# A gated delta block on eight cores: solve and recurrence four slots later, one projection half spread over seven slots, convolutions in halves

## The chip, the cores and the metric

One Trainium2 chip, all 8 cores, one launch. Each core has the sequence up to its own 128 tokens (moved so that its own tokens stand last in a frame of 1024) and all weights; nothing passes between the cores. The metric is the device time in microseconds (us) of the slowest core. Engines: PE = TensorE, DVE = VectorE, ACT = ScalarE, POOL = GpSimd, SP = SyncE, which issues the DMAs.

## What the kernel must compute

The block merges a gated delta rule (8 heads, width 128, chunks of 64 in the reference, of 128 tokens in the kernel) with a sparse attention; the change touches the delta rule alone.

```python
qkv = causal_dwconv_silu(jnp.concatenate([qa, ka, va], axis=-1), conv_w[l])   # 4 taps
qa = l2norm(qa...) * GDN_DK ** -0.5 ; ka = l2norm(ka...) ; beta = sigmoid(ba)
a_mat = jnp.where(strict, jnp.einsum('bhnid,bhnjd->bhnij', kb, k) * gamma, 0.0)
sol = lax.linalg.triangular_solve(a_mat + eye, rhs, left_side=True, lower=True)
def step(S, xs):                      # one chunk after the other
    v_new = u_n - w_n @ S
    o = qg_n @ S + attn_n @ v_new
    S = S * exp(dl_n) + kd_n.T @ v_new
```

## The kernel before

The program has four phases: a front (norm, modulation, index scores), the sparse attention, the delta rule (`phase_delta`, 406 of 686 us), and a merge. Inside a phase each engine runs a list of its own, written out by a loop over *slots*; the engines meet at semaphores only, and each engine issues strictly in its written order. So an instruction that waits holds up all that its engine has behind it.

**Slots of the delta phase.** A head has 24 slots (`SLOTS`), head h begins at slot 24h, and `u = slot - 24h` runs up to 101, so up to five heads are at different stages in one slot. I call `slot % 24` the offset. PE works in pairs of slots (L1741 and below): first the weight projection of both slots, then `fill`, then one recurrence step for each running head, then the rest by u.

**Projection** (`project`, L1543). k, v and q of a head are pieces m = 3h, 3h+1, 3h+2, each 1024 tokens in halves of 512 (q: only the last 132 tokens). In each slot two of eight 128-row blocks are multiplied, three f16 products each (`three`, L111). By offset: k half 0 in 0 to 3, half 1 in 4 to 7; v in 8 to 11 and 12 to 15; 16 to 19 nothing; q in 20 to 23. Halves 0 and 1 go to PSUM banks 0 and 1. ACT evicts each (`evict`, L1200: a copy into `raw` at L1221, or L1218 for q, and a scaled copy at L1225) in the last slot of its group, DVE adds the other three taps (`convolve`, L1331, three instructions over 1024 columns at L1340: k at offsets 8, 9, 10, v at 17, 19, 22, q at 23, 24, 25), and ACT applies SiLU (`smooth`, L1227) at u = 11, 24, 26.

**Weights.** SP loads piece m (`load`, L1095) at offsets 6, 14 and 22; ACT casts it (`cast`, L1265) at offsets 4, 12 and 20; the low part (`rest`, L1085) is made one slot later, by POOL for k and by DVE for v and q.

**Fill.** Beside heads 0 to 3, PE multiplies one 512-column piece of the output gates (`fill`, L1697; eight f32 products of 512 columns at L1712, offsets 14 to 21, in bank 0). Its weights come through a ring of four buffers of 1 MB. At `OUT` = offset 22, ACT evicts it with a function that needs a table load (L1321), SP loads the next two ring buffers, and PE waits for that eviction (`filled`, L1069) before the first k product of the next head.

**System and solve.** At u = 12 PE multiplies k by itself (`products`, L1564), DVE makes norms and the lower triangular system (`lengths` L1343, `scales` L1365, `system` L1376, u = 12 to 15), SP sends its diagonal blocks through DRAM (`diagonal`, L1102), POOL inverts them (`substitute`, L1144; `base_ok`), and DVE spreads the result at u = 31 (`expand`, L1403). The inverse is then doubled in three rounds on PE (`middle16` to `outer64`, u = 34 to 44, two slots apart), with DVE or ACT work between two of them: `x16` L1505 at u = 35, `flip32` L1492 and L1439 at 36, `x32` copies by ACT L1288 at 38, `flip64` L1480 and L1439 at 40, `x64` by ACT L1284 at 42, `values` L1401 at 42 and 43, the last corner L1473 and `keys` L1362 at 44 and 45.

**Recurrence** (`recur`, L1650; `step_of`, L1038). From u = 44 (`FIRST`; odd heads two slots later) a head makes 24 steps, one each two slots: PE, then DVE `residual` L1445, PE, ACT `normal` L1253, PE, DVE `advance` L1454. Two heads run beside each other. After slot 192 there is no projection left: heads 5 to 7 end their recurrence, DVE makes the last head's substitution itself (`last_base`, L1422), PE makes the last gate pieces and begins the output product (`meet`).

Of the kernel before, what the change touches and what calls it, by code (L numbers as in the profile page):

```python
# [24 lines left out]
T = 1024  # L25
# [950 lines left out]
def phase_delta(nc, g):  # L976
# [6 lines left out]
    with ExitStack() as ctx:  # L983
# [53 lines left out]

        def step_of(h, u):  # L1038

            e = u - FIRST - 2 * (h % 2)  # L1040
            return e // 2 if e >= 0 and e % 2 == 0 and e // 2 < 3 * NT else None

        def before(h, each):

            return h // 2 * each

# [10 lines left out]
        OUT = [START[n] + 8 for n in range(len(FILL))]  # L1057
        STEP = {START[n] + k: (n, k) for n in range(BESIDE) for k in range(KD)}
# [3 lines left out]
        FILL_BANK = [0 if n < BESIDE else (n - BESIDE) % 2 for n in range(len(FILL))]  # L1062
# [4 lines left out]
        NORM = SLOTS * (EARLY - 1) + FIRST + 2 + 6 * NT + 4  # L1067
# [130 lines left out]
        def _(act):  # L1198
            def evict(h, j):
# [17 lines left out]
                if nn == 2:  # L1217
                    nc.scalar.copy(raw[:, m % 2, PAD:PAD + QW], bank(1)[:, 0:QW]).then_inc(raw_ok, 1)  # L1218
                    y, came = qy[:, h % 3], bank(1)[:, PAD:QW]
                else:  # L1220
                    nc.scalar.copy(raw[:, m % 2, PAD + half * BANK:PAD + (half + 1) * BANK], bank(j % 2)).then_inc(raw_ok, 1)  # L1221
                    cols = slice(half * BANK, (half + 1) * BANK)
                    y, came = (ky[:, h % 4, cols], vy[:, h % 2, cols])[nn], bank(j % 2)
# [3 lines left out]
            def smooth(h, nn):  # L1227
                y = (ky[:, h % 4], vy[:, h % 2], qy[:, h % 3])[nn]
                act.wait_ge(conv, 9 * h + 3 * nn + 3)
# [41 lines left out]
            for slot in range(END):  # L1271
# [7 lines left out]
                for h in heads(slot):  # L1279
                    u = slot - SLOTS * h  # L1280
                    if u == 42:
# [3 lines left out]
                    if u == 38:  # L1285
# [38 lines left out]
        def _(dve):  # L1324
# [5 lines left out]
            def convolve(h, nn, j):  # L1330
                m = 3 * h + nn  # L1331
                tap = h + 24 * j + 8 * ORDER[nn]
                dve.wait_ge(raw_ok, 2 * (6 * h + 2 * nn + 2))
                if j:
                    dve.wait_ge(conv, 3 * m + j)
# [124 lines left out]
            for slot in range(END):  # L1460
# [7 lines left out]
                for h in heads(slot):  # L1468
                    u = slot - SLOTS * h
                    if u == 44:  # L1470
# [3 lines left out]
                    if u in (42, 43):  # L1474
                        values(h, u - 42)
                    if u == 40:
# [10 lines left out]
                    if u == 36:  # L1487
# [12 lines left out]
                    if u == 35:  # L1500
# [7 lines left out]
                    if u == (33 if h in (0, H - 1) else 31):  # L1508
# [10 lines left out]
                    if u in (44, 45):  # L1519
                        keys(h, u - 44)  # L1520
                    if u in (8, 9, 10):
                        convolve(h, 0, u - 8)
                    if u in (17, 19, 22):
                        convolve(h, 1, (17, 19, 22).index(u))
                    if u in (23, 24, 25):
                        convolve(h, 2, u - 23)
# [9 lines left out]
                if slot % 8 == 5 and 3 <= slot // 8 + 2 < PIECES and not by_pool(slot // 8 + 2):  # L1536
                    rest(nc.vector, dve, slot // 8 + 2)

        @block.tensor
        def _(pe):  # L1540
            mm = nc.tensor.matmul

            def project(slot):  # L1543
                m, half, quarter = slot // 8, slot // 4 % 2, slot % 4
                if m >= PIECES:
                    return
                n = 2 * m + half
                if m % 3 == 2 and half == 0:
                    return
                if quarter == 0:  # L1550
                    pe.wait_ge(w_ready, m + 1)
                    if n >= 2:
                        pe.wait_ge(raw_ok, 2 * (n - 1))
                    if m % 3 == 0 and 1 <= m // 3 <= BESIDE:
                        filled(pe, m // 3 - 1)
                cols = slice(T - QW, T) if m % 3 == 2 else slice(half * BANK, (half + 1) * BANK)
                for k in (2 * quarter, 2 * quarter + 1):
                    last = three(nc.tensor, bank(half)[:, 0:cols.stop - cols.start], w_hi[:, m % 3, k], w_lo[:, m % 3, k],
                                 g.h_hi[:, k, cols], g.h_lo[:, k, cols], k == 0, k == KD - 1)
                if quarter == 3:  # L1560
                    last.then_inc(proj, 2 if m % 3 == 2 else 1)
# [136 lines left out]
            def fill(slot):  # L1698
# [6 lines left out]
                n, k = STEP[slot]  # L1705
                if k == 0:

                    pe.wait_ge(raw_ok, 12 * n + 6)
                s = 2 * CHUNK[FILL[n]] + k // HALF_K
                if k % HALF_K == 0:  # L1710
                    half_here(pe, g, s)
                last = mm(bank(FILL_BANK[n]), g.h_own[:, k], g.ring[:, s % RING, k % HALF_K], start=(k == 0), stop=(k == KD - 1))  # L1712
                if k % HALF_K == HALF_K - 1:
                    last.then_inc(g.own_used, 1)
# [24 lines left out]
            for slot in range(0, END, 2):  # L1739
# [11 lines left out]
                for h in heads(slot):  # L1751
                    u = slot - SLOTS * h
# [214 lines left out]
```

## Time and profile before

| | us |
|---|---|
| median of 3 runs (range) | 688.48 (686.28 to 691.12) |
| the profiled execution | 688.3 |
| its span, slowest core (core 5 of 8) | 686.5 |
| the other cores | 674.9 to 686.2 |

The profile is of core 5. PE is busy 596.1 us (87%), DVE 412.0 (60%), ACT 276.1 (40%), POOL 177.1 (26%). On that core the first k product of the delta phase starts at 245.9 us, those of heads 1 to 7 at 278.6, 327.9, 374.1, 424.2, 466.4, 509.1 and 552.5, slot 192 starts at 594.5, and the last step of the recurrence ends at 651.9; these are read off the timeline by counting the products of the written order. The bounds of the windows below are these times. "Idle before" in a row is the engine's idle time ahead of that group, with what ended it behind the arrow.

### The profile page before, as it was taken

What the parts mean: (1) busy time and instruction counts of PE and PEld (TensorE: products, weight loads), DVE (VectorE), ACT (ScalarE), POOL (GpSimd) and SP (SyncE); (2) the same over time, 40 slices, a digit from 0 to 9 for tenths busy, and PEclk for the clock granted to TensorE, in tenths of its full rate; (3) what the DMA queues carried; (4) which work ended last, traced back from release to release, by engine and by line L of the source; (5) the groups of instructions that cost most, each with busy time, mean ns of one, the idle gap of its engine ahead of it and who ended that gap; (6) DMA issues with size and microseconds to landing.
All of it is one profiled execution on the core that took longest, in us unless ns stands there. A gap on an engine that the chain in (4) does not pass through costs nothing. (4 is left out here: it accounts for less than half of the span.)

```text
span 686.5 us, 11437 instructions; the slowest of 8 cores (674.9 to 686.5 us)
## 1 busy us (share of the span) xinstructions
PE 596.1 (87%) x4438; PEld 372.8 (54%) x4438; DVE 412.0 (60%) x899; ACT 276.1 (40%) x460; POOL 177.1 (26%) x273
## 2 busy tenths in 40 slices
PE   0599789899999889979898998999989899787875
PEld 0356338754678535445465565576665666556432
DVE  2456689999444016466476466684884957865222
ACT  3445423493343006342543453555443563523110
POOL 0100100372220022534823434244245341001000
PEclk9969899999999999989998999999999999989989
DMA  8989335438300250533624316225122230260350
GB/s 231 292 288 295 140 122 193 180 125 301 128 32 2 82 199 32 136 118 95 211 63 102 148 64 134 114 65 125 30 82 79 66 95 1 68 243 1 123 214 31
DMA packets 29734, 86.72 MB, mean 126 GB/s; under 512 B 11656, under 2 KB 13168, under 8 KB 23408
## 3 DMA queue, kind: packets, MB, share of 16 engines
q1 hardware_dynamic: 29680, 85.99, 39.2%
q8 instruction: 35, 0.57, 0.4%
q14 instruction: 19, 0.16, 0.1%
HBM read 84.88 MB, written 1.09 MB: 125 GB/s over the span
## 5 line engine op out<-in xcount | busy, mean ns | idle before, releaser
L113 PE MATMUL ps<-g_h_hi,g_w_hi 128*128 128x512 f16 (+2 forms) x368 | 131.8, 365 | 12.3 <-ACT g_late L1321 7.4
L115 PE MATMUL ps<-g_h_hi,g_w_lo 128*128 128x512 f16 (+2 forms) x368 | 131.9, 365 | 0.0
L114 PE MATMUL ps<-g_h_lo,g_w_hi 128*128 128x512 f16 (+2 forms) x368 | 131.9, 365 | 0.0
L113 PEld LDWEIGHTS ps<-g_h_hi,g_w_hi 128*128 128x128 f16 (+1 forms) x368 | 37.5, 102 | 46.8 <-issue 11.4
L1253 ACT ACTIVATE c_n_sb<-ps,c_s_neg 128x128 f32<-128x128 f32 x56 | 20.6, 367 | 94.4 <-PE ps L1659 84.1
L115 PEld LDWEIGHTS ps<-g_h_hi,g_w_lo 128*128 128x128 bf16 (+1 forms) x368 | 37.3, 101 | 38.3 <-issue 4.8
L1156 POOL TENSOR_TENSOR c_base<-g_late,c_base 128x120 f32<-128x120 f32 (+14 forms) x105 | 38.4, 366 | 70.4 <-DMA g_late<-diagonal_blocks 61.4
L114 PEld LDWEIGHTS ps<-g_h_lo,g_w_hi 128*128 128x128 f16 (+1 forms) x368 | 37.4, 102 | 32.1 <-issue 5.3
L1158 POOL TENSOR_TENSOR c_base<-c_base 128x120 f32<-128x120 f32 (+14 forms) x105 | 39.6, 377 | 8.2
L1445 DVE SCALAR_TENSOR_TENSOR c_r_sb<-ps,g_decays,c_vs 128x128 f32<-128x128 f32 x56 | 19.4, 347 | 35.1 <-PE ps L1654 35.0
L1090 POOL TENSOR_TENSOR g_w_lo<-g_w,g_w_hi 128x1024 bf16<-128x1024 f32 x7 | 14.9, 2128 | 92.5 <-ACT g_w_hi L1269 92.5
L1340 DVE SCALAR_TENSOR_TENSOR c_ky<-c_raw,g_cols,c_ky 128x1024 f32<-128x1024 f32 x24 | 30.7, 1280 | 13.2 <-ACT c_ky L1225 12.2
L1090 DVE TENSOR_TENSOR g_w_lo<-g_w,g_w_hi 128x1024 bf16<-128x1024 f32 x14 | 17.2, 1226 | 28.1 <-ACT g_w_hi L1269 28.1
L1340 DVE SCALAR_TENSOR_TENSOR c_vy<-c_raw,g_cols,c_vy 128x1024 f32<-128x1024 f32 x24 | 32.9, 1369 | 0.3
L1454 DVE SCALAR_TENSOR_TENSOR c_state<-c_state,g_decays,ps 128x128 f32<-128x128 f32 x48 | 16.5, 343 | 25.6 <-PE ps L1678 25.3
L1659 PE MATMUL ps<-c_r_sb,c_t 128*128 128x128 f32 x112 | 23.9, 296 | 8.8 <-DVE c_r_sb L1445 8.8
L1221 ACT COPY c_raw<-ps 128x512 f32<-128x512 f32 x32 | 18.5, 577 | 30.7 <-PE ps L115 30.5
L1712 PE MATMUL ps<-g_ring,g_h_own 128*128 128x512 f32 x64 | 30.6, 605 | 0.0
L1166 POOL TENSOR_TENSOR g_late<-g_late,g_csum 128x1024 f32<-128x1024 f32 x8 | 15.3, 1911 | 59.0 <-DMA g_late<-cumulative_sums 59.0
L1654 PE MATMUL ps<-c_state,c_ky 128*128 128x128 f32 x112 | 22.8, 286 | 6.1 <-DVE c_state L1454 6.1
L121 PE MATMUL ps<-g_late,g_const 128*8 128x128 f32 x48 | 7.2, 320 | 23.9 <-DVE g_late L445 23.9
L156 PE MATMUL ps<-g_ring,g_h_own 128*128 128x512 f32 x64 | 27.8, 592 | 0.0
(306 smaller groups left out, 1315.4 us busy)
## 6 DMA issues: line engine op xcount, KB each, us to landing
g_ring<-in_w_own SPq DMA_DIRECT2D x38, 1024.0 KB, 7.6
g_w<-in_w_kv SPq DMA_DIRECT2D x24, 512.0 KB, 9.2
a_ada<-in_w_mod SPq DMA_DIRECT2D x8, 1024.0 KB, 8.8
g_late<-diagonal_blocks SPq DMA_DIRECT2D x32, 256.0 KB
a_xt<-in_xt_dram SPq DMA_DIRECT2D x8, 512.0 KB, 11.1
g_late<-cumulative_sums SPq DMA_DIRECT2D x8, 512.0 KB, 4.3
g_w<-in_w_latent SPq DMA_DIRECT2D x1, 1024.0 KB, 14.8
b_uk<-in_uk_dram SPq DMA_DIRECT2D x1, 1024.0 KB, 8.2
```

The lines of the kernel that those rows point to most:

```text
L113: pe.matmul(out, a_hi, b_hi, start=first, stop=False)
L114: pe.matmul(out, a_hi, b_lo, start=False, stop=False)
L115: return pe.matmul(out, a_lo, b_hi, start=False, stop=last)
L156: last = nc.tensor.matmul(out, rows(half * HALF_K + k), g.ring[:, s % RING, k], start=(half == 0 and k == 0), stop=(half == 1 and k == HAL ...
L1090: ops.tensor_tensor(w_lo[:, m % 3], w32[:, m % 2], w_hi[:, m % 3], ALU.subtract).then_inc(w_ready, 1)
L1156: nc.gpsimd.tensor_tensor(part, table[:, j, :, j + 1:BASE], tc[:, :, j:j + 1].broadcast_to([P, NT, left]), ALU.mult).then_inc(sub, 1)
L1158: nc.gpsimd.tensor_tensor(tc[:, :, j + 1:BASE], tc[:, :, j + 1:BASE], part, ALU.subtract).then_inc(sub, 1)
L1253: nc.scalar.activation(n_sb[:, c], at(6 + c, 1), ACT.Copy, scale=(s_neg if i else s_pos)[:, i, h:h + 1]).then_inc(n_ok[c], 1)
L1340: nc.vector.scalar_tensor_tensor(out=y, in0=came, scalar=taps[:, tap:tap + 1], in1=y, op0=ALU.mult, op1=ALU.add).then_inc(conv, 1)
L1654: mm(at(6 + c, 0), ky[:, h % 4, tok], state[:, c], start=True, stop=True).then_inc(ks[c], 1)
L1659: last = mm(at(6 + c, 1), t2[:, h % 3, i], r_sb[:, c], start=True, stop=True)
L1712: last = mm(bank(FILL_BANK[n]), g.h_own[:, k], g.ring[:, s % RING, k % HALF_K], start=(k == 0), stop=(k == KD - 1))
```

## The change

Five edits, all in `phase_delta`.

1. `later(h)` (4 slots, 2 for the last head) is taken off u for `expand`, the three rounds, `values`, `keys` and the recurrence; `scores`, `square_q`, `products`, `system` and `substitute` stay.
2. v's second half is multiplied in one quarter each at offsets 12, 14, 16, 18; q in two slots, 21 and 22. Its bank now alternates with the head (`bank_of`). ACT's evictions are at offsets 3, 7, 11, 19, 23.
3. The fill is moved to offsets 13 to 18 (1, 1, 2, 1, 2, 1 products) into the bank of v's first half, and `OUT` to offset 19. PE waits for v's first eviction before it and for the fill's eviction before the first q product (offset 21) of the same head.
4. Each k and v convolution is two times three instructions over 512 columns: k at 4, 5, 6 and 8, 9, 10, v at 17, 18, 19 and 21, 22, 23, q at 24, 25, 26. SiLU of v and q at u = 25 and 28.
5. DVE's `rest` of v moves from offset 21 to offset 2 of the head that uses it.

```diff
+        def later(h):
+            return 4 if h + 1 < H else 2
         def step_of(h, u):
-            e = u - FIRST - 2 * (h % 2)
+            e = u - FIRST - later(h) - 2 * (h % 2)
+        PROJECT = {4 * j + q: [(j, q)] for j in range(3) for q in range(4)}
+        PROJECT.update({12 + 2 * q: [(3, q)] for q in range(4)})
+        PROJECT.update({21 + half: [(5, 2 * half), (5, 2 * half + 1)] for half in range(2)})
+        EVICT = {3: 0, 7: 1, 11: 2, 19: 3, 23: 5}
+        def bank_of(h, j):
+            return (5 * h + min(j, 4)) % 2
+        def evicted(h, j):
+            return 12 * h + (2, 4, 6, 10, 10, 12)[j]
...
-        OUT = [START[n] + 8 for n in range(len(FILL))]
-        STEP = {START[n] + k: (n, k) for n in range(BESIDE) for k in range(KD)}
+        OUT = [START[n] + (5 if n < BESIDE else 8) for n in range(len(FILL))]
+        BESIDES = {0: [0], 1: [1], 2: [2, 3], 3: [4], 4: [5, 6], 5: [7]}
+        STEP = {START[n] - 1 + d: (n, ks) for n in range(BESIDE) for d, ks in BESIDES.items()}
...
-        FILL_BANK = [0 if n < BESIDE else (n - BESIDE) % 2 for n in range(len(FILL))]
+        FILL_BANK = [bank_of(n, 2) if n < BESIDE else (n - BESIDE) % 2 for n in range(len(FILL))]
...
-        NORM = SLOTS * (EARLY - 1) + FIRST + 2 + 6 * NT + 4
+        NORM = SLOTS * (EARLY - 1) + FIRST + later(EARLY - 1) + 2 + 6 * NT + 4
...
+                    v = u - later(h)
-                    if u == 38:
+                    if v == 38:
                         act.wait_ge(xm, 3 * h + 2)
...
-                    if u in (11, 24, 26):
-                        smooth(h, (11, 24, 26).index(u))
-                    if u % 4 == 3 and u < SLOTS:
-                        evict(h, u // 4)
+                    if u in (11, 25, 28):
+                        smooth(h, (11, 25, 28).index(u))
+                    if u in EVICT:
+                        evict(h, EVICT[u])
...
-                dve.wait_ge(raw_ok, 2 * (6 * h + 2 * nn + 2))
+                dve.wait_ge(raw_ok, evicted(h, 5 if nn == 2 else 2 * nn + half))
...
-                    y, came = (ky[:, h % 4], vy[:, h % 2])[nn], raw[:, m % 2, PAD - 3 + j:PAD - 3 + j + T]
+                    y, came = (ky[:, h % 4, cols], vy[:, h % 2, cols])[nn], raw[:, m % 2, PAD - 3 + j + half * BANK:PAD - 3 + j + (half + 1) * BANK]
...
-                    if u == (33 if h in (0, H - 1) else 31):
+                    if v == (33 if h in (0, H - 1) else 31):
                         expand(h)
...
-                if slot % 8 == 5 and 3 <= slot // 8 + 2 < PIECES and not by_pool(slot // 8 + 2):
-                    rest(nc.vector, dve, slot // 8 + 2)
+                if slot % SLOTS in (2, 5) and 3 <= (slot - 3) // 8 + 2 < PIECES:
+                    rest(nc.vector, dve, (slot - 3) // 8 + 2)
...
+                for j, quarter in PROJECT.get(slot % SLOTS, []):
+                    if quarter == 0:
+                        pe.wait_ge(w_ready, m + 1)
+                        if j >= 2:
+                            pe.wait_ge(raw_ok, evicted(h, j - 2 if j < 5 else 2))
+                        elif h:
+                            pe.wait_ge(raw_ok, evicted(h - 1, (3, 5)[j]))
+                        if j == 5 and h < BESIDE:
+                            filled(pe, h)
...
+                n, ks = STEP[slot]
+                if ks[0] == 0:
+                    pe.wait_ge(raw_ok, evicted(n, 2))
```

## Rows read from the trace of the kernel before

**Rows 1.** Windows, heads 1, 3, 4, 5, 7, then the rest: busy, PEclk.

```profile
278.60:327.90 49.30, 42.87 (x332) 23.58 (x333) 27.21 (x62) 19.43 (x31) 20.60 (x36) 0.93 0.44 130
374.10:424.20 50.10, 47.64 (x379) 29.98 (x380) 30.43 (x76) 22.10 (x41) 19.73 (x37) 0.94 0.37 111
424.20:466.40 42.20, 41.08 (x363) 27.72 (x364) 27.48 (x73) 19.74 (x35) 16.61 (x32) 0.92 0.34 103
466.40:509.10 42.70, 38.97 (x365) 25.90 (x363) 31.03 (x75) 20.07 (x37) 17.86 (x34) 1.00 0.30 77
552.50:594.50 42.00, 38.78 (x365) 25.86 (x363) 30.00 (x78) 18.99 (x38) 10.23 (x30) 1.00 0.16 40
594.50:651.90 57.40, 45.84 (x362) 29.54 (x362) 29.76 (x95) 18.20 (x44) 3.28 (x2) 0.94 0.39 129
```

**Rows 2.** Windows: first slots of head 2 (two rows), last half of head 5.

```profile
327.90:332.40 4.50, 4.50 (x15) 2.00 (x15) 0.82 (x2) 4.12 (x6) 3.73 (x10) 0.62 1.02 284
332.40:335.20 2.80, 2.80 (x16) 1.48 (x14) 0.99 (x3) 0.32 (x2) 2.19 (x8) 1.00 1.01 405
487.10:509.10 22.00, 18.95 (x237) 14.52 (x234) 20.36 (x55) 10.44 (x18) 7.61 (x4) 1.00 0.20 52
```

**Rows 3.** Lines of PE, delta phase: xcount, busy us, mean ns, idle before.

```profile
L1712 PE MATMUL ps<-g_ring,g_h_own 128*128 128x512 f32 x64 | 30.6, 605 | 0.0
...
L1569 PE MATMUL ps<-c_ky 128*128 128x128 f32 x128 | 16.3, 281 | 0.0
...
L1638 PE MATMUL ps<-c_corner,c_a_t 64*64 64x64 f32 x128 | 9.7, 229 | 1.5 <-DVE c_corner L1439 1.4
...
L1609 PE MATMUL ps<-g_late,c_a_t 64*64 64x32 f32 x256 | 9.0, 220 | 0.0
...
L1625 PE MATMUL ps<-c_flip,c_a_t 32*32 32x32 f32 x256 | 5.5, 192 | 0.4 <-DVE c_flip L1439 0.4
```

**Rows 4.** Waits: us in total, times, longest us.

```profile
DVE g_late L1412 <- POOLq L1161: 8.5, 4, 3.2
...
PE ps L113 <- ACT g_late L1321: 7.4, 3, 2.5
```

**Rows 5.** Timeline of PE where head 4 begins: start us, us.

```profile
424.18 0.41 PE L113 MATMUL ps<-g_h_hi,g_w_hi 128*128 128x512 f16 x1 [2.46 <-ACT g_late L1321]
```

**Rows 6.** Timeline of ACT ahead of that product.

```profile
422.14 1.28 ACT L1321 ACT_TABLE_LOAD   x1
423.43 0.60 ACT L1321 ACTIVATE g_late<-ps 128x512 f32<-128x512 f32 x1
```

**Rows 7.** Lines of DVE in the delta phase.

```profile
L1340 DVE SCALAR_TENSOR_TENSOR c_ky<-c_raw,g_cols,c_ky 128x1024 f32<-128x1024 f32 x24 | 30.7, 1280 | 13.2 <-ACT c_ky L1225 12.2
...
L1340 DVE SCALAR_TENSOR_TENSOR c_qy<-c_raw,g_cols,c_qy 128x128 f32<-128x128 f32 x24 | 8.7, 363 | 0.8
L1369 DVE TENSOR_SCALAR c_sse<-c_ssk 128x8 f32<-128x8 f32 x8 | 7.2, 900 | 0.3
```

**Rows 8.** Lines of ACT in the delta phase.

```profile
L1221 ACT COPY c_raw<-ps 128x512 f32<-128x512 f32 x32 | 18.5, 577 | 30.7 <-PE ps L115 30.5
...
L1225 ACT ACTIVATE c_vy<-ps,g_cols 128x512 f32<-128x512 f32 x16 | 11.1, 693 | 0.0
...
L1230 ACT ACTIVATE c_ky<-c_ky 128x1024 f32<-128x1024 f32 x8 | 8.5, 1057 | 23.7 <-DVE c_ky L1340 23.7
...
L1288 ACT COPY c_x<-ps 32x256 f32<-32x256 f32 x8 | 2.9, 363 | 28.1 <-PE ps L1625 28.1
```

**Rows 9.** Timeline of SP between heads 0 and 1.

```profile
282.53 0.99 SPq L1100 DMA_DIRECT2D g_w<-in_w_kv  x1
283.56 3.53 SPq L138 DMA_DIRECT2D g_ring<-in_w_own  x2
```

**Rows 10.** Timeline of ACT in head 1, offset 4.

```profile
294.43 1.05 ACT L1269 CAST g_w_hi<-g_w 128x1024 f16<-128x1024 f32 x1 [9.23 <-DMA g_w<-in_w_kv]
```

**Rows 11.** Timeline of DVE: the last head's inverse is spread.

```profile
610.35 1.22 DVE L1419 TENSOR_TENSOR c_t<-c_base,g_const 128x1024 f32<-128x1024 f32 x1
```

More of the change, by code:

```diff
@@ L1469, in _ @@
                     u = slot - SLOTS * h
-                    if u == 44:
+                    v = u - later(h)
+                    if v == 44:
                         dve.wait_ge(tx, 3 * h + 3)
@@ L1518, in _ @@
                         scales(h)
-                    if u in (44, 45):
-                        keys(h, u - 44)
+                    if v in (44, 45):
+                        keys(h, v - 44)
+                    if u in (4, 5, 6):
+                        convolve(h, 0, 0, u - 4)
                     if u in (8, 9, 10):
[L1522 to L1526, printed above, removed]
+                        convolve(h, 0, 1, u - 8)
+                    if u in (17, 18, 19):
+                        convolve(h, 1, 0, u - 17)
+                    if u in (21, 22, 23):
+                        convolve(h, 1, 1, u - 21)
+                    if u in (24, 25, 26):
+                        convolve(h, 2, 0, u - 24)
                 if slot in LAST_BASE:
@@ L1543, in project @@
             def project(slot):
-                m, half, quarter = slot // 8, slot // 4 % 2, slot % 4
-                if m >= PIECES:
+                h = slot // SLOTS
+                if h >= H:
                     return
[L1547 to L1561, printed above, removed]
+                for j, quarter in PROJECT.get(slot % SLOTS, []):
+                    nn, half = divmod(j, 2)
+                    m = 3 * h + nn
+                    if quarter == 0:
[6 more added lines that the diff above has]
+                            filled(pe, h)
+                    cols = slice(T - QW, T) if nn == 2 else slice(half * BANK, (half + 1) * BANK)
+                    for k in (2 * quarter, 2 * quarter + 1):
+                        last = three(nc.tensor, bank(bank_of(h, j))[:, 0:cols.stop - cols.start], w_hi[:, nn, k], w_lo[:, nn, k],
+                                     g.h_hi[:, k, cols], g.h_lo[:, k, cols], k == 0, k == KD - 1)
+                    if quarter == 3:
+                        last.then_inc(proj, 2 if nn == 2 else 1)
             def products(h, half):
@@ L1704, in fill @@
                     return
[L1705 to L1714, printed above, removed]
+                n, ks = STEP[slot]
+                if ks[0] == 0:
+                    pe.wait_ge(raw_ok, evicted(n, 2))
+                for k in ks:
+                    s = 2 * CHUNK[FILL[n]] + k // HALF_K
+                    if k % HALF_K == 0:
+                        half_here(pe, g, s)
+                    last = mm(bank(FILL_BANK[n]), g.h_own[:, k], g.ring[:, s % RING, k % HALF_K], start=(k == 0), stop=(k == KD - 1))
+                    if k % HALF_K == HALF_K - 1:
+                        last.then_inc(g.own_used, 1)
             def turn_outputs():
@@ L1752, in _ @@
                     u = slot - SLOTS * h
+                    v = u - later(h)
                     for half in range(HALVES):
-                        if u == 44:
+                        if v == 44:
                             turn_k(h, half)
-                        if u == 42:
+                        if v == 42:
                             turn_v(h, half)
```

43 lines of the change are left out of this document (23 added, 20 removed).

## The prediction

> **What bounds the kernel now.** I read the windows first, cut at the heads' starts [rows 1]. Heads 4 to 7, which have no fill, take 42.0 to 43.4 us (170.3 us for the four), with PE busy for 38.8 to 41.1 of them. A window of a head's first slots [rows 2], the second row, gives PE's prices: twelve 512-column products and one f32 product take 2.80 us at full clock, so 0.215 and 0.22 us. From these a head's work on PE is: 96 wide products 20.6, q's 24 short ones by their columns 1.4, 33 f32 products (8 `products`, 24 of the recurrence, 1 `scores`) 7.3, 16 transposes at 0.11 1.8, and the solve, whose three kinds of group, counted from first start to next start, take 1.05, 0.62 and 1.07 (their rows, divided by 8 heads, are 1.13, 0.69 and 1.21 with the drain of the last product [rows 3]), twice each, 5.5. Sum 36.6 us. So 42.6 - 36.6 = 6.0 us of a head is time in which PE has nothing it may do.
>
> Where it stands shows in two more places. In the second half of head 5 VectorE is busy for 20.36 of 22.00 us and PE for 18.95, in the third row [rows 2]: there VectorE sets the pace, since v's projection is over at offset 15 and PE has only short work that waits for VectorE. And VectorE sat idle four times, 8.5 us in all, for POOL's inverse before `expand` [rows 4]. Heads 1 to 3 are bound elsewhere: PE waits 2.46 us for the eviction of the fill before a head's first product, three times [rows 4, 5], because ACT needs a table load of 1.28 and the function of 0.60 [rows 6]. Each is followed by a fall of the granted clock to 1.2 GHz: the same twelve products and one then took 4.50 us at a mean grant of 0.62, 1.7 more [rows 2].
>
> **Edits 1 and 4, heads 4 to 7.** I lay the new order out by pairs of slots for one head without fill, zero where PE begins offset 10. PE: 3.0 (offset 10), 3.5 (12: a quarter 1.3, two steps 0.44, `products` 1.8), 2.8 (14, with `middle16`), 2.8 (16, `outer16`), 2.4 (18, `middle32`), 1.8 (20), 3.1 (22, transposes of v and `middle64`): 19.4. VectorE: a half convolution is taken as 0.76 us, on the line through 363 ns for 128 and 1280 ns for 1024 columns [rows 7]; 12 of them cost 9.1 where 6 whole ones cost 7.7 to 8.0, so VectorE gets 1.2 us more per head (bounds: 0 if only columns counted, 3.6 if each half kept 0.36 of its own on top of half of the whole). With the rows of the other steps: offset 10 attention, last quarter of k and `expand` 3.2; 12 `lengths` 2.1 and `scales` 0.8; 14 `system` 2.1 and x16 0.9; 16 the corner and flip32 1.75 and a half of v's tap 0.76; 18 two more 1.5; 20 flip64 2.2 and one 0.76; 22 `values` and two 2.9; and two recurrence operations of 0.3 in one pair of three, one in the others. That is 22 to 23 us against PE's 19.4. Following both lists: k's last tap ends at 4.5, SiLU (1.06 [rows 8]) at 5.7, so `products` wait 0.95; x16 is done at 13.1, and `outer16` waits 1.05; flip32 at 16.2, 0.35; flip64 at 21.6, 0.85; PE reaches the next head at 22.7 instead of 19.4. At offsets 0 to 8 PE has 17.3 us and VectorE 11, so the lag is made good. A head is then 40.0 us. POOL's inverse is due 25 us after `system`, at 39, and `expand` asks for it at 44: that wait goes. Before, the four heads took 170.3, of which 1.7 is the fall of the clock behind the third fill: 168.6. New 160.0: **-8.6 us**. Bounds: -22 (bare work, 146.4) to +2 (each wait twice as long, one fall a head). `scales` alone can move it: its mean is 0.9 us [rows 7], yet its single executions are 0.17 to 2.1.
>
> **Edit 3, the fill.** Two waits are new. First: the fill's first product now stands at offset 13 behind one quarter, not behind two, and asks for v's first eviction. ACT makes that after k's SiLU, so it ends at 5.7 + 0.58 + 0.69 less the overlap of the two [rows 8], at 6.8; PE is there at 4.3: 2.5 us. Behind it in PE's list stand the recurrence and `products`, so it replaces their 0.95. Second: the q product at offset 21 asks for the fill's eviction. On ACT that stands behind the x32 copies, which wait for `middle32`, the last thing PE does at offset 18, and behind the eviction of v's second half. So from the end of `middle32`: two copies 0.85, eviction 1.15, table load 1.3, function 0.6, PE again: 4.0 us, in which PE has nothing, in heads 1 to 3; in head 0, with no `middle32`, 2.4. The old wait at the next head's start (2.46) goes. With fill PE has 26.3 us in offsets 10 to 22 (eight products of 0.86; 0.96 each in their row [rows 3]), so VectorE keeps up and only 0.35 is added: head 2 and 3 wait 6.85 each against 2.6 now: **+4.2 each, +8.4**. I count the falls of the clock as three before and three after. Bounds: +2 (ACT's copies and eviction already done) to +18 (a fall that lasts through the short products).
>
> **Edit 3, the DMAs.** SP is late: it issues q's weights and then two ring buffers at 282.5 to 287 [rows 9], held by the diagonal's transfers. With `OUT` at 19 the ring's 2 MB go first. ACT's cast in head 1 waited 9.23 us for these weights, until 294.4 [rows 10], PE behind it, while the head's transfers ran at up to about 400 GB/s (last column) [rows 2]. 2.1 MB at that rate is 5.2 us later; 0.7 of it is given back by an earlier `system` in head 0. PE passes this point at about 300 rather than 296, and head 0's 2.4 us lies under the same wait. Following PE, ACT and VectorE to slot 48, PE gets there at 331.4 against 327.9: **+3.5** (bounds 0 and 6: the weights as early as now, or all of 5.2 and the first wait of the fill as well). In the later heads this DMA arrives some 26 us after `system`, when PE is at offset 28 to 30, and only a cast stands behind it: nothing. About 2 us of work of heads 1 to 3 moves into the next head and takes off some 3 us at slot 96 that come back in the tail; I take 0.9 of it off here. Heads 0 to 3: 3.5 + 8.4 - 0.9 = **+11**, and I take **+9**, as some of head 3's 1.6 us of small waits lie under the new ones.
>
> **Edits 2 and 5.** The projections' counts are the same, and no bank is asked for before ACT is done with it. v's `rest` is needed by offset 8 and made at 2. SP's load of the next k weights then waits for it, some 7 us, and nothing needs them before offset 12. Both 0.
>
> **The tail.** Its 57.4 us (last row) [rows 1] begin at slot 192. There VectorE will be 2.9 us behind, and the last corner, `keys` and q's taps (3 us) now stand behind that point, ahead of its 15-step substitution, on which `expand` of the last head waits. Now `expand` ends 17.0 us after slot 192 [rows 11]; new at 19.9, and `middle16` one pair later. From there both have the same 29 pairs. **+3.6** (0, if the ring's arrival holds it as before, to 6).
>
> **Sum.** On the profiled execution of 688.3 us (span 686.5 and 1.8 around it): +9 - 8.6 + 3.6 = +4.0: 692.3. The median is 688.48, so I say **692.5 us**.
>
> **The rivals.**
> *VectorE keeps up (faster).* If the half convolutions let the recurrence slip between them, heads 4 to 7 come near PE's bare 36.6 us: 168.6 - 146.4 = 22 gained. For it: VectorE is busy for only 27 to 31 us of a head's 42 [rows 1]. Against: 22 us of work in offsets 10 to 22. All of it: +9 - 22 + 3.6, 679; half and a shorter wait for the fill: 681. Chance 0.23.
> *The clock falls in the fill heads (slower).* The 4.0 us wait is longer than the 2.46 that already ended at 1.2 GHz, and behind it stand 5 us of short products, where now the wide ones of the next head follow. If that stretch runs at 1.2 GHz, it costs up to 5.2 instead of 1.7 in heads 1 to 3, 10 in all, and the 2.5 us wait another 1.7 in two heads: 692.3 + 10 + 3.4 = 706. It decides from 1 us more per head. For it: a gap of 2.46 us already ended at 0.62 [rows 2, 5]. Against: the grant may be back before the short ones. Chance 0.31. The Trainium skill, TensorE: Matmul & The Clock Gate, section "Why this matters for your kernels", says to leave no long idle gaps between bursts of matmuls, as the clock goes back to half; the trace agrees, with 0.62 behind a gap of 2.46 us. By that rule both new waits would fall, and the sum would be this rival's 706; by the count of such waits before, three for three [rows 4], it is 692.
> *The change does not take the POOL wait away.* The diagonal's transfers come earlier only if `system` does; then 4 us of slack are lost, and the 8.5 us stay [rows 4]: 697. Chance 0.05, within the slower case.
>
> **How the numbers follow.** Likeliest is my sum, no change that can be told: 0.41 (its own range 682 to 695). Faster 0.23; slower, with the POOL case, 0.36. About 1% is what a measurement of this kernel tells from no change: 681.6 and 695.4. The range takes in the faster rival's 679 with some room and most of the slower one: 677 to 706.
>
> **What would show it.** Right: heads 4 to 7 at 40 us with VectorE near its limit in offsets 10 to 22; no wait of PE at a head's first product, but three of about 4 us at the first q product, put down to L1321's function; waits of 2 to 3 us before the fill's first product in heads 2 and 3; ACT's cast in head 1 waiting to about 299; the last `expand` about 20 us after slot 192. Wrong: heads 4 to 7 at 37 or at 42; a wait at q under 2 us; PEclk low through the ends of heads 1 to 3.

## The result, and the profile after

The changed kernel takes 704.22 us (median of 4 runs, 702.61 to 705.56); its ratio to the kernel before is 1.0225, 95% interval 1.0173 to 1.0278. It is slower by 2.2%. The number forecast was 692.5 and the likeliest case "no change"; 704 lies in the range, on the side of the rival in which the clock falls. The profiled execution took 705.56, its span 703.8 on core 2, 17.3 more than before.

The windows of that core, cut at the heads' starts as before (us; busy us and instructions of PE, PEld, DVE, ACT, POOL; PEclk; DMA share; GB/s), heads 1 to 5, 7 and the rest:

```profile
279.70:336.60 56.90, 44.59 (x309) 24.46 (x307) 27.81 (x61) 18.35 (x27) 18.71 (x37) 0.84 0.37 108
336.60:388.60 52.00, 45.80 (x354) 29.43 (x352) 32.11 (x74) 20.28 (x32) 26.44 (x46) 0.90 0.44 121
388.60:441.00 52.40, 46.42 (x379) 30.47 (x378) 30.65 (x80) 21.90 (x37) 17.13 (x34) 0.93 0.35 104
441.00:481.80 40.80, 38.16 (x364) 26.01 (x364) 31.95 (x82) 20.32 (x37) 12.81 (x22) 1.00 0.29 96
481.80:522.30 40.50, 38.04 (x364) 25.93 (x364) 32.33 (x82) 20.21 (x37) 20.28 (x34) 1.00 0.30 80
...
563.40:602.10 38.70, 37.91 (x365) 25.95 (x363) 30.57 (x83) 18.34 (x35) 13.17 (x30) 1.00 0.14 36
602.10:669.40 67.30, 56.51 (x392) 38.66 (x391) 33.61 (x104) 19.88 (x49) 3.27 (x2) 0.82 0.33 110
```

Against [rows 1]: heads 4 to 7 are shorter (161.1 us against 170.3), with PE at full clock throughout; head 1 is 7.6 longer and the tail 9.9, both with the granted clock at 0.82 to 0.84 where it was 0.93 and 0.94. Over all of heads 0 to 3 this core lost 19.2 us, so the difference is +19.2 - 9.2 + 9.9 - 2.6, the last for what lies around the phase.

The two waits that were forecast are there, in the list of waits (us in total, times, longest us):

```profile
PE ps L113 <- ACT g_late L1344: 14.5, 4, 4.0
...
PE ps L1743 <- ACT c_vy L1247: 4.1, 2, 2.2
```

The first is the q product's: 2.41 us in head 0 and 4.04 in each of heads 1 to 3. The timeline of ACT ahead of it in head 2 shows what it is made of, and PE's row below it that PE stood all that time; the last row is the window behind it (columns as above):

```profile
377.50 0.36 ACT L1311 COPY c_x<-ps 32x256 f32<-32x256 f32 x1 [9.05 <-PE ps L1656]
377.88 0.36 ACT L1312 COPY c_x<-ps 32x256 f32<-32x256 f32 x1
378.26 0.59 ACT L1243 COPY c_raw<-ps 128x512 f32<-128x512 f32 x1
378.75 0.69 ACT L1247 ACTIVATE c_vy<-ps,g_cols 128x512 f32<-128x512 f32 x1
379.46 1.28 ACT L1344 ACT_TABLE_LOAD   x1
380.75 0.60 ACT L1344 ACTIVATE g_late<-ps 128x512 f32<-128x512 f32 x1
```
```profile
381.49 0.27 PE L113 MATMUL ps<-g_h_hi,g_w_hi 128*128 128x132 f16 x1 [4.04 <-ACT g_late L1344]
```
```profile
381.40:388.60 7.20, 7.11 (x84) 6.63 (x84) 3.89 (x9) 1.30 (x2) 5.15 (x13) 0.62 1.08 211
```

From the wait to the next head's start the clock is granted at 0.62 in the mean: three quarters of this time, in which q's short products and the solve stand, pass at 1.2 GHz. Counted on all eight cores: behind the 32 q waits the clock fell 32 times, behind 19 waits of more than 1.5 us for the fill's bank 7 times, all in head 2, and the longest of them, 2.72 us, was not among the seven. Behind the old wait at a head's first product [rows 4, 5] it had fallen 16 times of 24: three of three on the core that the prediction read, fewer on the others.

The order of DMAs and the tail, on ACT and DVE:

```profile
299.04 1.04 ACT L1291 CAST g_w_hi<-g_w 128x1024 f16<-128x1024 f32 x1 [11.90 <-DMA g_w<-in_w_kv]
```
```profile
622.11 1.22 DVE L1443 TENSOR_TENSOR c_t<-c_base,g_const 128x1024 f32<-128x1024 f32 x1
```

The cast waits to 299.0 (294.4 before [rows 10]). PE's wait before `scores` of head 0, which stands behind that cast, is 6.8 us on this core (3.9 on the profiled core before) and 1.5 to 7.1 over the eight:

```profile
PE ps L1630 <- ACT c_q_junk L1264: 6.8, 1, 6.8
```

The last inverse is spread 21.3 us after slot 192, which starts at 602.05 (17.0 before [rows 11]). POOL's inverse, which DVE waited for four times [rows 4], has no row among the waits any more. Windows behind the last solve show where the tail goes:

```profile
626.00:632.00 6.00, 4.58 (x79) 4.09 (x80) 4.09 (x11) 2.06 (x5) 0.00 (x0) 0.77 0.01 3
632.00:638.00 6.00, 6.00 (x36) 5.42 (x34) 2.69 (x6) 1.21 (x4) 0.00 (x0) 0.50 0.00 0
638.00:644.00 6.00, 4.11 (x30) 3.47 (x28) 2.22 (x6) 1.66 (x5) 1.51 (x1) 0.78 0.00 0
644.00:650.00 6.00, 5.93 (x24) 4.75 (x24) 3.15 (x11) 1.54 (x4) 1.76 (x2) 0.52 0.00 0
```

PE looks busy here, but the mean grant of the four is 0.64: in 17 of these 24 us its clock is at 1.2 GHz.

Which core is the slowest changes from run to run, so the experiments are read by the median over the cores. For each core the three stretches are cut by counting products, and the time at 1.2 GHz in each is added up from the granted clock:

| kernel | heads 0-3 | heads 4-7 | tail | of it at 1.2 GHz |
|---|---|---|---|---|
| before | 175.2 | 169.8 | 57.5 | 10.9, 15.1, 6.8 |
| changed | 192.6 | 160.1 | 65.6 | 30.7, 0.0, 23.9 |
| e1_out_first | 181.7 | 162.6 | 64.5 | 17.0, 6.8, 17.1 |
| e2_keep_clock | 187.6 | 160.6 | 66.9 | 13.7, 1.7, 23.9 |
| e3_ring_late | 187.3 | 160.8 | 64.4 | 30.7, 1.7, 17.1 |
| e4_old_fill | 179.6 | 170.5 | 64.6 | 17.2, 25.5, 20.5 |
| e5_later0 | 192.2 | 170.5 | 55.5 | 29.0, 10.2, 3.4 |
| e6_tail_clock | 191.9 | 160.7 | 62.8 | 30.7, 1.7, 6.8 |
| e7_whole | 197.7 | 156.3 | 65.6 | 35.8, 0.0, 20.5 |
| e8_three | 168.3 | 162.4 | 67.1 | 8.5, 5.1, 23.9 |
| e9_two | 177.9 | 162.4 | 66.5 | 17.1, 6.8, 23.9 |
| e10_last_heads | 167.0 | 167.9 | 59.9 | 6.8, 5.1, 13.7 |
| e11_whole_late | 168.3 | 156.2 | 66.1 | 8.5, 0.0, 22.2 |
| e12_gates_late | 168.3 | 156.2 | 65.2 | 10.2, 0.0, 18.8 |

In some executions part of the cores ran at a lower clock than otherwise: the table leaves these cores out (of e5 and e12 it has cores 0 to 3, of e6 cores 0, 1, 4 and 5, of e1 all but core 2), the medians of times below leave such executions out, and where few times were left they stand without a ratio.

### The profile page after: what moved, and what is told of

Read it like the earlier page. It is cut to its first block and busy times, and to the rows that moved or that the text cites. A ratio compares the mean times of both kernels' runs of the same rounds, so it can differ in the third digit from the quotient of the medians.

```text
span 703.8 us, 11517 instructions; the slowest of 8 cores (690.0 to 703.8 us)
## 1 busy us (share of the span) xinstructions
PE 604.2 (86%) x4438; PEld 383.6 (55%) x4438; DVE 430.0 (61%) x947; ACT 276.5 (39%) x460; POOL 182.0 (26%) x273
## 5 line engine op out<-in xcount | busy, mean ns | idle before, releaser
L113 PE MATMUL ps<-g_h_hi,g_w_hi 128*128 128x512 f16 (+2 forms) x368 | 134.5, 369 | 19.4 <-ACT g_late L1344 14.5
L114 PE MATMUL ps<-g_h_lo,g_w_hi 128*128 128x512 f16 (+2 forms) x368 | 134.0, 368 | 0.0
L115 PE MATMUL ps<-g_h_hi,g_w_lo 128*128 128x512 f16 (+2 forms) x368 | 133.7, 367 | 0.0
L1178 POOL TENSOR_TENSOR c_base<-g_late,c_base 128x120 f32<-128x120 f32 (+14 forms) x105 | 43.7, 416 | 76.4 <-DMA g_late<-diagonal_blocks 67.3
L1275 ACT ACTIVATE c_n_sb<-ps,c_s_neg 128x128 f32<-128x128 f32 x56 | 20.5, 367 | 101.8 <-PE ps L1690 88.7
L1364 DVE SCALAR_TENSOR_TENSOR c_ky<-c_raw,g_cols,c_ky 128x512 f32<-128x512 f32 x48 | 39.6, 828 | 14.0 <-ACT c_ky L1247 12.0
L1364 DVE SCALAR_TENSOR_TENSOR c_vy<-c_raw,g_cols,c_vy 128x512 f32<-128x512 f32 x48 | 42.4, 884 | 2.5 <-ACT c_vy L1247 0.8
L1690 PEld LDWEIGHTS ps<-c_r_sb,c_t 128*128 128x128 f32 x112 | 19.9, 207 | 15.6 <-DVE c_r_sb L1469 11.0
L1685 PEld LDWEIGHTS ps<-c_state,c_ky 128*128 128x128 f32 x112 | 20.7, 212 | 13.9 <-DVE c_state L1478 5.3
```

What stands on the lines that cost most here:

```text
L113: pe.matmul(out, a_hi, b_hi, start=first, stop=False)
L114: pe.matmul(out, a_hi, b_lo, start=False, stop=False)
L115: return pe.matmul(out, a_lo, b_hi, start=False, stop=last)
L1178: nc.gpsimd.tensor_tensor(part, table[:, j, :, j + 1:BASE], tc[:, :, j:j + 1].broadcast_to([P, NT, left]), ALU.mult).then_inc(sub, 1)
L1275: nc.scalar.activation(n_sb[:, c], at(6 + c, 1), ACT.Copy, scale=(s_neg if i else s_pos)[:, i, h:h + 1]).then_inc(n_ok[c], 1)
L1364: nc.vector.scalar_tensor_tensor(out=y, in0=came, scalar=taps[:, tap:tap + 1], in1=y, op0=ALU.mult, op1=ALU.add).then_inc(conv, 1)
```

## The experiments

The theory to test: the mechanisms were as forecast, and the time that the forecast lacks is the granted clock, which falls behind the new waits and in the tail. The rivals: the waits alone, the DMAs, the lag of VectorE.

**e1_out_first.** ScalarE's order alone:

```diff
             for slot in range(END):
+                if slot + 1 in OUT[:BESIDE]:
+                    finish(OUT.index(slot + 1))
                 for h in heads(slot):
...
-                if slot in OUT:
+                if slot in OUT[BESIDE:]:
```

> Only ScalarE's order is changed: beside heads 0 to 3 the fill's function (table load 1.28 us, function 0.60) goes ahead of all that ScalarE has in offset 18, so ahead of the x32 copies and of the eviction of v's second half. If the q wait (2.41 and three times 4.04 us) and the fall of the clock behind it are what heads 0 to 3 lose, the wait shrinks to under 1 us in heads 1 to 3 and to about 1.9 in head 0, the falls at offset 18 to 21 (277.7, 380.1, 431.3 us on core 2) go, and heads 1 to 3 take 3 (wait alone) to 6 us (wait and clock) less each: 704.2 - 10 to 18 = 686 to 694. If only the wait costs and the clock falls anyway at the next wait, 692 to 695. If the DMAs or VectorE bound heads 0 to 3, the time moves by under 4 us.

Measured: 694.85 us, ratio to the kernel before 1.0099 (1.0067 to 1.0131), as all ratios here. Heads 0 to 3 give 10.9 us back, the q wait is 0.8 at most, and behind none of the 32 does the clock fall. What seems to limit the gain is the next wait: on core 3 `scores` of head 0 now waits 8.4 us (3.7 with the change alone) for what ACT does behind its late cast, and in that wait the clock still falls.

```profile
PE ps L1634 <- ACT c_q_junk L1264: 8.4, 1, 8.4
...
PE ps L113 <- ACT g_late L1300: 0.9, 2, 0.8
```

So the first theory holds for the q wait and its falls; the time lies just outside its 686 to 694 and in the 692 to 695 of the second case, in which the next wait brings a fall.

**e2_keep_clock.** The wait stays, but TensorE does something in it:

```diff
                         if j == 5 and h < BESIDE:
+                            pe.wait_ge(at_ok, NT * (h + 1))
+                            for _ in range(16 if h else 9):
+                                mm(bank(4), w_hi[:, 2, 0], g.h_hi[:, 0, 0:BANK], start=True, stop=True)
                             filled(pe, h)
```

> Ahead of the q wait TensorE gets 16 (head 0: 9) wide f16 products into a bank that nobody reads, extra work that lies in the wait. Every wait of the kernel stays, only the idle time at this place goes. If the fall of the clock behind this wait is the dearer half, the granted clock stays at 2.4 GHz through the ends of heads 0 to 3 (no falls at offsets 18 to 21), the heads get 1.7 to 3.4 us shorter each, and the time is 704.2 - 6 to 12 = 692 to 698. If the clock costs nothing here because TensorE waits for others anyway, the time stays within 2 us of 704. If the products come too late and delay q, it is 706 or more.

Measured: 699.28 us, ratio 1.0117 (1.0021 to 1.0212). Heads 0 to 3: 187.6, the time at 1.2 GHz in them 13.7 instead of 30.7. The window from offset 18 of head 2 to offset 0 of head 3, on core 0, is at full clock:

```profile
369.00:382.10 13.10, 12.33 (x135) 8.61 (x134) 6.77 (x14) 8.27 (x12) 8.43 (x22) 1.00 0.87 233
```

So the clock at this place is worth 5.0 us (192.6 - 187.6), with the time of the wait kept. The other 5.9 of e1's 10.9 I put down to the wait itself; that is an estimate, as e1 also delays ScalarE's other work.

**e3_ring_late.** SP's order alone (`slot in RINGS`, with `RINGS = [START[n] + 8 ...]`, in place of `slot in OUT`).

> SP issues the two ring buffers at offset 22 again, behind q's weights, and ScalarE's eviction of the fill stays at offset 19. If the order of the DMAs costs what I worked out, ScalarE's cast in head 1 waits for its weights until about 294 rather than 299 us on the slowest core, and head 1, 50.2 to 56.9 us over the cores, is nearer 50 on all of them: 704.2 - 3.5 to 6 = 698 to 701. If the arrival is a matter of which cores get the memory first, and not of the order, the cores with 6.8 to 7.1 us of wait before `scores` of head 0 stay, and the time stays within 2 us of 704.

Measured: 694.9 and 695.45 us. The cast in head 1 begins at 287.6 us on core 2 (299.0 with the change), but at 292.9 on core 3 (293.2). The wait before `scores` of head 0 is gone on six cores and 1.1 and 3.5 us on two. Head 1 is 47.8 in the median instead of 52.5, and heads 0 to 3 give 5.3 us back. The order is what costs, on some cores much and on some little; it costs more than the forecast's 3.5, and the time is below the 698 expected.

```profile
287.60 1.04 ACT L1292 CAST g_w_hi<-g_w 128x1024 f16<-128x1024 f32 x1 [2.03 <-DMA g_w<-in_w_kv]
```

**e4_old_fill.** Edits 2 and 3 undone (projection, eviction, banks, fill and `OUT` as before):

```diff
+        PROJECT = {4 * j + q: [(j, q)] for j in (0, 1, 2, 3, 5) for q in range(4)}
+        EVICT = {3: 0, 7: 1, 11: 2, 15: 3, 23: 5}
+        STEP = {START[n] + k: (n, [k]) for n in range(BESIDE) for k in range(KD)}
...
+                        if j == 0 and 1 <= h <= BESIDE:
+                            filled(pe, h - 1)
```

> Edits 2 and 3 are undone: projections, evictions, banks, fill and its function stand as before the change; the solve and recurrence stay four slots farther back, the convolutions in halves, v's `rest` at offset 2. If the loss sits in edit 3, heads 0 to 3 take about 178 us as before, heads 4 to 7 keep about 161 (170.3 before), and only the tail's loss of up to 10 us stays: 704.2 - 19 = 683 to 687. If the two waits only replaced what the later solve would lose anyway, heads 0 to 3 stay over 190 us: 695 or more. If the gain of heads 4 to 7 came from spreading v's second half (edit 2) and not from edits 1 and 4, they go back to 42 to 43 us each, and the time is 691 to 697.

Measured: 698.67 us, ratio 1.0104 (0.9994 to 1.0214): the third case for heads 4 to 7, with the first's heads 0 to 3 and tail, and a time above the third's 691 to 697. Heads 0 to 3 return to 179.6, but heads 4 to 7 to 170.5 as well. Without v's quarters nothing wide stands beside the solve at offsets 16 to 20: PE waits for DVE's `flip32` and `x16` (5.3 and 4.6 us on core 3, 1.2 and 1.6 with the change; its wait for the recurrence is not longer, 4.7 against 6.0), and 25.5 us of these heads run at 1.2 GHz. The waits of core 3, over its whole span:

```profile
PE ps L1653 <- DVE c_flip L1460: 5.3, 5, 1.2
PE ps L1687 <- DVE c_r_sb L1466: 4.7, 3, 2.6
PE ps L1646 <- DVE c_x L1527: 4.6, 5, 2.9
```

**e5_later0.** Edit 1 undone: `later(h)` returns 0.

> Edit 1 alone is undone: later(h) is 0, so the solve, the recurrence and the end of the list stand as before the change; projections, fill, convolutions and rest stay as in the changed kernel. With edits 2 and 3 undone heads 4 to 7 lost all of their gain (169 to 174 us for the four). If the gain is edit 2's alone, they stay at 160 to 164 here; if it takes edits 1 and 2 together, they go to 166 or more. The tail is 57 us again (mean of the cores 65.8 with the change) if its loss is edit 1's, and stays at 64 or more if it is the lag of VectorE that the moved taps bring. Heads 0 to 3 get shorter by 4 to 8 us, as the x32 copies no longer stand ahead of the fill's function. Sum by the first of each: 704.2 - 9 - 6 = 689; by the second of each: 700 or more.

Measured on cores 0 to 3, whose spans are 691.6 to 697.4: heads 4 to 7 170.5, the tail 55.5. So the gain of heads 4 to 7 takes edits 1 and 2 together, and the tail's loss is edit 1's. In the heads it is POOL's wait that edit 1 takes away: it is back at 13.2 us on core 0, once each in heads 5, 6 and 7, which take 42.9, 45.8 and 43.1, and head 4, which does not meet it, takes 38.8. Heads 0 to 3 did not get 4 to 8 us shorter, as expected, but stayed (192.2); why is open.

```profile
DVE g_late L1436 <- POOLq L1183: 13.2, 3, 5.0
```
```profile
431.50:470.30 38.80, 38.21 (x365) 25.77 (x363) 31.11 (x83) 20.12 (x37) 13.96 (x21) 1.00 0.25 89
470.30:513.20 42.90, 38.46 (x365) 25.74 (x363) 32.14 (x81) 20.09 (x37) 19.60 (x34) 1.00 0.27 76
513.20:559.00 45.80, 42.80 (x364) 29.48 (x362) 31.82 (x83) 20.23 (x37) 19.11 (x34) 0.89 0.25 72
...
602.10:657.60 55.50, 44.81 (x362) 29.05 (x362) 29.95 (x97) 18.03 (x43) 3.27 (x2) 0.97 0.38 130
```

**e6_tail_clock.** Extra products in the tail:

```diff
+                if slot in range(206, 224, 2):
+                    filled(pe, BESIDE)
+                    for _ in range(2):
+                        mm(bank(FILL_BANK[BESIDE]), w_hi[:, 2, 0], g.h_hi[:, 0, 0:BANK], start=True, stop=True)
```

> In the pairs 206 to 222, after the last projection, TensorE gets two wide f16 products each (18 in all, 0.215 us each at full clock, 3.9 in all) into a bank that nobody reads: extra work, nothing else is changed. If the tail's loss is the clock (17 to 27 us at 1.2 GHz after slot 192, 3.4 to 6.8 before the change), the falls behind slot 206 go, and the tail falls from 64 to 67 us to 58 to 62, the time to 698 to 700. If the tail is long because VectorE's chain and the recurrence are, the extra products only add: 704 to 708.

Measured: the tail takes 62.8 us instead of 65.6, with 6.8 us at 1.2 GHz instead of 23.9; the lowest time of the kernel is 701.15, between the two cases. On core 4:

```profile
595.10:657.90 62.80, 52.51 (x410) 33.88 (x409) 33.26 (x103) 19.70 (x49) 3.27 (x2) 0.95 0.34 116
```

The falls behind slot 206 are gone, and the tail is shorter by 2.8 us though it holds 3.9 more work: of its loss of 8.1 (65.6 - 57.5) the clock is 2.8 to 6.7 by this estimate, by how much of the added work lay in waits. The tail missed its window of 58 to 62 by little.

**e7_whole.** Edit 4 undone: k and v again by three instructions over 1024 columns, k at offsets 8 to 10, v at 21 to 23.

> Edit 4 alone is undone: the convolutions are three instructions over 1024 columns again, k at offsets 8 to 10, v at 21 to 23. A half took 0.83 (k) and 0.88 us (v), not the 0.76 that I worked with, so VectorE gets 12 x 0.86 - 6 x 1.28 = 2.6 us less to do in a head. If the halves cost more than they give, heads 4 to 7 stay at 160 or get shorter, and the time is 700 to 704. If they pay because k's and v's taps begin before the second half is there, SiLU of v and its transposes come late in the offsets 22 to 2, the heads get 0.5 to 2 us longer each, and the time is 707 to 715.

Measured: 703.25 us in its profiled execution. Heads 4 to 7 take 156.3, 3.8 less, and heads 0 to 3 197.7, 5.1 more: the halves cost in one half of the phase what they give in the other. On core 4 heads 4 to 6 all take the same:

```profile
440.00:479.00 39.00, 37.79 (x364) 25.92 (x362) 29.50 (x76) 20.20 (x37) 16.07 (x26) 1.00 0.29 98
479.00:518.00 39.00, 37.86 (x365) 25.92 (x364) 29.39 (x76) 20.16 (x37) 19.95 (x34) 1.00 0.30 84
518.00:557.00 39.00, 37.79 (x364) 25.94 (x364) 29.62 (x76) 20.27 (x37) 19.98 (x34) 1.00 0.32 84
```

**e8_three.** e1, e3 and, beside heads 0 to 3, the eviction of v's first half ahead of k's SiLU:

```diff
+                    early_evict = u == 11 and h < BESIDE
+                    if early_evict:
+                        evict(h, EVICT[u])
                     if u in (11, 25, 28):
                         smooth(h, (11, 25, 28).index(u))
-                    if u in EVICT:
+                    if u in EVICT and not early_evict:
```

> Three moves together, no work added or taken: the fill's function ahead of offset 18 on ScalarE, the ring buffers behind q's weights on SP, and beside heads 0 to 3 the eviction of v's first half ahead of k's SiLU. If the q wait, the order of the DMAs and the fill's first wait are all that heads 0 to 3 lost (mean of the cores 193.1 us, 175.2 before the change; the first alone gave 184.3, the second 187.8), they come to 174 to 179, heads 4 to 7 stay at 160 to 163, the tail stays at 64 to 67, and the time is 684 to 689. If the parts overlap (with the first gone, `scores` of head 0 waited 8.4 to 12.8 us for the same DMA), heads 0 to 3 stay at 182 to 186 and the time is 692 to 697.

Measured: 679.86 and 680.82 us (before, beside them: 686.51 and 687.74). Heads 0 to 3 take 168.3, less than before the change (175.2) and less than the first case said. VectorE's list is that of the changed kernel, so its lag is not what these heads had lost. Heads 2 and 3 on core 1, at full clock throughout:

```profile
327.60:369.70 42.10, 41.74 (x354) 25.92 (x353) 30.15 (x74) 20.19 (x32) 22.93 (x35) 1.00 0.47 135
369.70:414.50 44.80, 44.41 (x379) 28.57 (x377) 32.37 (x81) 21.69 (x37) 21.04 (x36) 1.00 0.43 127
```

**e9_two.** e8 without SP's part.

> The three moves without the one on SP: the ring's 2 MB go ahead of q's weights again, ScalarE's two reorderings stay. With all three heads 0 to 3 took 163 to 172 us (mean of the cores 168), with the fill's function moved alone 184. If the fill's first wait is what stood between these two (its fall of the clock, too), heads 0 to 3 take 168 to 174 here, and head 1 alone pays 3 to 6 us for the DMA: 684 to 689. If it was the order of the DMAs, they stay at 178 to 185: 692 to 697.

Measured: 691.80 us, ratio 1.0041 (0.9998 to 1.0084); heads 0 to 3 177.9 in the median and 179.8 in the mean of the cores, by which the two cases were put: the second case, with a time just below its 692. From e1 the fill's first wait is worth 3.8 (181.7 - 177.9), from here the order of the DMAs 9.6 (177.9 - 168.3), nearly twice its 5.3 alone: with the q wait gone, head 1 reaches its late weights earlier and waits longer for them (5.7 to 11.8 us before `scores`, 1.5 to 7.1 with the change).

**e10_last_heads.** e8 with `later(h)` = (4, 4, 4, 4, 4, 2, 2, 0)[h].

> The three moves, and later(h) is 4 for heads 0 to 4, 2 for heads 5 and 6, 0 for head 7. With later(h) = 0 everywhere the tail took 55.5 us, with 4 and 2 at the end 64 to 67. If the last head's own lateness makes the tail, it comes to 56 to 59 here and the time to 672 to 676; heads 6 and 7 give back 1 to 3 us. If it is heads 5 and 6, whose recurrence still stands two slots later beside it, the tail stays at 61 or more: 678 to 682.

Measured: 680.66 us, ratio 0.9873 (0.9824 to 0.9921). Against e8 the tail falls by 7.2 to 59.9, between the two cases, and heads 4 to 7 give back 5.5, more than the 1 to 3 expected, with POOL's wait back (4.0 us on core 3). The time is the second case's: what the tail gained the heads lost.

**e11_whole_late.** e8 with whole convolutions from head 4 on, halves in heads 0 to 3.

> The three moves, and from head 4 on the convolutions are three instructions over 1024 columns again, in heads 0 to 3 halves as in the change. If the price of the halves (12 x 0.86 against 6 x 1.28 us of VectorE in a head) is what keeps heads 4 to 7 over 39 us, they take 156 to 157 us, as with whole convolutions everywhere, and heads 0 to 3 stay at 163 to 172: 4 us less than the three moves alone, 675 to 680. If the whole ones gained there only because heads 0 to 3 handed over less work, they take 159 to 163: 679 to 684.

Measured: 679.76 us, ratio 0.9847 (0.9784 to 0.9910): 1.5% below the kernel before and, by the two ratios, 3.7% below the changed one (0.9847 / 1.0225 = 0.963). It is the lowest ratio of all, though not clear of e10's. Heads 4 to 7 take 156.2, heads 0 to 3 168.3: the first case.

**e12_gates_late.** e11 with the last gate pieces ten slots later (`START[n]` = 24 H + 12 + 6 (n - 4), was 24 H + 2 + 6 (n - 4)).

> The kernel of e11_whole_late with the two last gate pieces (8 strips each and a sum, some 10 us of TensorE) begun ten slots later, at 204 and 210 instead of 194 and 200; nothing is added or taken. The tail took 64 to 67 us on seven of eight cores there, 61 on the one whose clock fell once (6.8 us at 1.2 GHz after slot 192, else 17 to 24). If the tail is long because the gates hold the recurrence ahead of the last `expand` (19.9 to 23.7 us after slot 192, 17 before the change) and leave the pairs behind it thin, `expand` comes 2 to 4 us earlier, those pairs are denser, the clock falls once, and the tail takes 58 to 62: 672 to 676. If thin pairs there are not the reason, the tail stays at 64 or more: 677 to 683.

Measured on cores 0 to 3: the tail stays at 65.2, the last inverse is spread at 19.7 to 20.7, hardly earlier. The theory of thin pairs falls as I put it: on core 2 only 3.4 us at 1.2 GHz are left behind slot 204, but 17.1 now begin 2.9 us behind slot 192, where the gates' work is missing. The time at 1.2 GHz was moved, not taken away.

## Why the prediction was right and where it failed

**Heads 4 to 7: size right, composition not.** Forecast -8.6 us, measured -9.2 on the profiled core and -9.7 in the median (169.8 to 160.1). In heads 4 to 6 offsets 10 to 22 took 23.3 to 23.9 us against the 22.7 laid out, offsets 0 to 8 17.2 against 17.3. But I had put the gain down to waits and counted one fall of the clock before, where the profiled core has three. Its PE was idle for 8.8 us instead of 11.7, and the larger part of the gain is busy time, 152.3 instead of 158.6 ([rows 1], and 39.8 in head 6). Most of that may be the clock: 10.2 us at 1.2 GHz before and none after are worth 5.1 at most, an estimate (half of the time). So the agreement in size is in part luck. I headed it "Edits 1 and 4" and costed edit 2 at 0; e4 and e5 show that it takes edits 1 and 2 together, each without the other gives nothing (170.5 twice, 169.8 before; e4 undoes edit 3 as well, but that touches heads 0 to 3 alone), and e7 and e11 that edit 4 takes some 4 us away.

**The lengths of the fill's waits: right.** 4.04 three times and 2.41 against 4.0 and 2.4; 2.16 and 1.94 against 2.5.

**The clock behind them: the step that failed.** "I count the falls of the clock as three before and three after" was the wrong term. The clock fell behind every q wait, and behind some of the fill's, and stayed down through the short products, as the rival had it. In the median, time at 1.2 GHz in heads 0 to 3 went from 10.9 to 30.7 us, and e2 shows what the part behind the q waits costs: 5.0 us. For these heads +9 became +17.4 (192.6 - 175.2). Of the 8.4 us between them this is 5.0 and the DMAs' term 1.8; 1.6 are not assigned. The prediction read the rule cited with the rival (the Trainium skill, TensorE: Matmul & The Clock Gate, section "Why this matters for your kernels": no long idle gaps between bursts of matmuls) as covering both waits. For the q waits the trace agrees, 32 falls of 32; for the fill's, 7 of 19, that reading was too wide.

That 704.22 came out near this rival's 706 is luck in part: the rival has +22.4 for heads 0 to 3 (9 + 10 + 3.4) and +3.6 for the tail, and the medians are +17.4 and +8.1.

**The DMAs: mechanism right, size small.** The cast went to 299.0, as forecast, though this core had begun 2.4 us earlier. The +3.5 measured 5.3 alone (e3), and 9.6 once the q wait is gone (e9 against e8).

**The tail: a term too small.** The last inverse is spread 21.3 us after slot 192, not 19.9, and "from there both have the same 29 pairs" was wrong: the pairs were the same, their clock was not. +3.6 was +8.1 in the median. e5 shows that edit 1 causes it, e6 that 2.8 to 6.7 of it are the clock, by the estimate given there. Why the clock falls there more often with the later order than with the earlier one stays open; e12 excludes only that the place of the gates decides it.

**The half convolutions.** 0.76 us was right where VectorE works alone (0.74 to 0.75, last section), but the mean was 0.83 for k and 0.88 for v, so 2.3 us more a head (10.2 against 7.9) rather than 1.2, within the bounds of 0 to 3.6.

**Edit 5** was not tried alone, so its 0 is not shown, but nothing speaks against it: on the profiled core v's `rest` of head 1 starts at 281.68 us with no idle time of VectorE before it. The long wait behind that, 11.54 us, is at q's `rest` (offset 5), which the kernel before has too, with 13.71.

**The faster rival's 681** does not follow from its terms: half of the 22 gives 688.3 + 9 - 11 + 3.6 = 690, and 681 needs the fill's whole 8.4 gone, not a shorter wait.

Together, by the medians over the cores: +17.4 - 9.7 + 8.1 = +15.8, and the times differ by 15.7 (704.22 - 688.48); the forecast was +9 - 8.6 + 3.6 = +4.0. Heads 0 to 3 missed by 8.4, by the clock and the DMAs, the tail by 4.5, by the clock in part; heads 4 to 7 missed by 1.1 only.

## What to carry to other kernels

Price a wait of TensorE with the work behind it, not only by its length: here the clock behind the q waits cost about as much (5.0 us) as the waits themselves (some 5.9, by e1 and e2). Read the falls on all cores before counting them: three of three on one core were 16 of 24 on eight. Before a function is moved on one engine, look at what stands ahead of it there; here two changes of order on ScalarE and one on SP turned +2.2% into a gain (e8: some 1%, by two times of either kernel; e11, with edit 4 kept to heads 0 to 3: 1.5%), and no work was saved. And of two edits that gain only together, undo each alone before either gets the credit.

## What the runs showed of the hardware

On the profiled core of the changed kernel a convolution over 512 columns took 0.74 to 0.75 us in the 58 of 96 that POOL left alone. Of the 38 that overlapped POOL's work 32 took 0.86 at most, and six took 1.63 to 2.85. All six began while POOL was at an instruction over 1024 columns that had begun first, and each ended some 0.55 us behind that instruction's end. The Trainium skill, SBUF — State Buffer, section "SBUF: two separate sides", says that a VectorE instruction with two SBUF inputs and a GpSimd instruction that reads SBUF take a shared port in turns, and that the second waits for the whole of the first; the trace agrees, 2.73 against 0.75. The rows by line show the mean alone:

```profile
L1364 DVE SCALAR_TENSOR_TENSOR c_vy<-c_raw,g_cols,c_vy 128x512 f32<-128x512 f32 x48 | 42.4, 884 | 2.5 <-ACT c_vy L1247 0.8
L1364 DVE SCALAR_TENSOR_TENSOR c_ky<-c_raw,g_cols,c_ky 128x512 f32<-128x512 f32 x48 | 39.6, 828 | 14.0 <-ACT c_ky L1247 12.0
```

And work of no use can pay: 57 wide products put into waits (e2) took heads 0 to 3 from 192.6 to 187.6 us, with 13.7 us of them at 1.2 GHz instead of 30.7. In the time of the whole kernel the gain, a ratio of 1.0117 after 1.0225, is not clear of the noise: the two intervals overlap.
